# Token chunks gathered and transposed as 128x128 squares; RWKV state laid out by head pairs, its increments in four banks

**Trace summary.** How to read it: one execution, slowest core, us unless ns; L and a number is a source line. 1 busy time by engine, 2 the same in 40 slices (tenths; PEclk the granted TensorE clock), 3 DMA queues, 4 the chain that set the end, 5 groups by cost and what they waited for, 6 DMA issues and landing times.

```text
span 2457.5 us, 43511 instructions
## 1 busy us (share of the span) xinstructions
PE 2050.4 (83%) x18726; PEld 1479.9 (60%) x18726; DVE 870.7 (35%) x1344; ACT 424.7 (17%) x837; POOL 152.2 (6%) x143
## 2 busy tenths in 40 slices
PE   7999998988999999988899997676667766666765
PEld 6999866767776888877799994222222222222231
DVE  4565553175236439200354343222212222212222
ACT  2100011340112110111234432011101111110101
POOL 0000000001000011100146310000000000000000
PEclk9999998899997999999999998878888888888887
DMA  4555442235223445432376668999999999999996
GB/s 143 154 155 172 135 130 85 70 93 149 71 71 87 148 129 154 123 97 61 105 202 204 203 237 333 421 420 421 422 421 420 421 422 421 421 421 422 422 422 250
DMA packets 355479, 593.26 MB, mean 241 GB/s; under 512 B 16944, under 2 KB 302000, under 8 KB 304864
## 3 DMA queue, kind: packets, MB, share of 16 engines
q1 hardware_dynamic: 332432, 566.16, 62.1%
q10 hardware_dynamic: 21616, 21.29, 2.6%
q0 software_dynamic: 1280, 3.54, 0.6%
HBM read 587.10 MB, written 3.87 MB: 240 GB/s over the span
## 4 chain that ended last, share of the span: by engine, by line
PE 53%; DMA 33%; DVE 5%; DVEq 3%; issue 2%; ACT 1%; SPq 1%; ACTq 1%; POOL 0%; POOLq 0%
PE bank L1882 25%; DMA arena<-in_e_up 19%; DMA arena<-in_e_down 12%; PE bank L1907 10%; PE bank L1000 4%; PE bank L1578 3%; PE bank L1602 2%; DVE arena L588 1%; PE bank L887 1%; DVE arena L585 1%; DVEq L586 1%; SPq L1499 1%; PE bank L1920 1%; DVEq L633 1%; DVE arena L582 1%
## 5 line engine op out<-in xcount | busy, mean ns | idle before, releaser
L1882 PE MATMUL bank<-arena 128*128 128x256 f32 (+3 forms) x2944 | 681.9, 392 | 0.2 <-ACT arena L2004 0.2
L1882 PEld LDWEIGHTS bank<-arena 128*128 128x128 f32 (+2 forms) x2944 | 555.7, 191 | 119.5 <-issue 25.6
L1578 PE MATMUL bank<-arena 128*32 128x256 f32 x4096 | 306.1, 463 | 157.7 <-DMA arena<-in_e_up 156.8
L1780 DVE TENSOR_TENSOR arena<-arena,bank 128x512 f32<-128x512 f32 x264 | 169.7, 684 | 525.4 <-PE bank L1555 512.7
L1578 PEld LDWEIGHTS bank<-arena 128*32 128x32 f32 x4096 | 158.6, 132 | 327.1 <-DMA arena<-in_e_up 144.1
L1602 PE MATMUL bank<-arena 128*32 128x512 f32 x1024 | 171.5, 830 | 105.4 <-DMA arena<-in_e_down 105.0
L2004 ACT ACTIVATE arena<-bank 128x256 f32<-128x256 f32 (+5 forms) x211 | 81.7, 388 | 905.3 <-PE bank L1882 648.9
L1907 PE MATMUL bank<-tokens_upper,weights_upper 128*128 128x272 f32 (+3 forms) x624 | 181.4, 291 | 3.4 <-DVEq L2120 3.0
L1907 PE MATMUL bank<-tokens_lower,weights_upper 128*128 128x272 f32 (+3 forms) x624 | 181.0, 290 | 0.0
L1907 PE MATMUL bank<-tokens_upper,weights_lower 128*128 128x272 f32 (+3 forms) x624 | 180.7, 290 | 0.0
L1602 PEld LDWEIGHTS bank<-arena 128*32 128x32 f32 x1024 | 44.4, 145 | 208.6 <-issue 179.2
(11 more groups left out here) (350 smaller groups left out, 1711.4 us busy)
## 6 DMA issues: line engine op xcount, KB each, us to landing
arena<-in_e_gate SPq DMA_DIRECT2D x64, 2048.0 KB, 28.4
arena<-in_e_up SPq DMA_DIRECT2D x64, 2048.0 KB, 32.9
arena<-in_e_down SPq DMA_DIRECT2D x64, 2048.0 KB, 30.9
arena<-in_w_in SPq DMA_DIRECT2D x116, 1024.0 KB, 5.2
arena<-in_w_branch SPq DMA_DIRECT2D x24, 1024.0 KB, 5.5
arena<-in_w_out ACTq DMA_DIRECT2D x16, 1024.0 KB, 7.0
arena<-in_w_q_up SPq DMA_DIRECT2D x8, 576.0 KB, 3.9
arena<-in_w_kv_up SPq DMA_DIRECT2D x4, 1024.0 KB, 4.9
```

The lines of the kernel that those rows point to most:

```text
L1578: mm = pe.matmul(psum[2][32 * q:32 * q + 32, 0:256], XGT[:, b, jj, 32 * m:32 * m + 32], w[:, :, k, 128 * q:128 * q + 128], start=h == 0 an ...
L1780: v.tensor_tensor(h, h, psum[MIX[m]][:, :], ALU.add)
L1882: mm = pe.matmul(psum[m % 2][0:rows, 0:cols], lhs, rhs, start=first, stop=last)
```

**Starting point.**

- median of 3 runs: 2457.1 us (2454.02 to 2459.2)
- profiled execution, time: 2459.27 us
- its span: 2457.5 us
- granted clock of TensorE, mean: 0.912
- busy: TensorE, VectorE, ScalarE, GpSimd: 2050.4, 870.7, 424.7, 152.2 us
- matmuls: 18726
- stretch 590 to 720 us: TensorE busy, clock: 116.80 us, 0.97
- stretch 1005 to 1190 us: TensorE busy, clock, DMA share: 162.33 us, 0.97, 0.30
- chain of waits: TensorE, DMA, VectorE: 53%, 33%, 5%

**Computes.**

```python
# 272 tokens (16 meta + 256), D = 2048
def chunk_step(S, inp):                 # gated DeltaNet, per chunk and head
    u_n, w_n, attn_n, q_n, k_n, gl_n = inp
    v_new = u_n - w_n @ S
    o = q_n @ S + attn_n @ v_new
    S = S * gl_n + k_n.T @ v_new
    return S, o

def step(S, inp):                       # RWKV-7, per token and head
    r_t, w_t, k_t, v_t, a_t, b_t = inp
    sa = S @ a_t
    S = S * w_t + sa[:, None] * b_t + v_t[:, None] * k_t
    return S, S @ r_t

merged = gate_a * (y_a @ Wb0) + gate_b * (y_b @ Wb1) + gate_c * (y_c @ Wb2)
h = h + merged @ w_out
h = h + moe(rmsnorm(h))                 # 32 experts, 2 per token
```

**Patch.**

`STG` and `STR` are new staging tiles. GpSimd copies a chunk's 32 tokens of all heads next to each other, so that four heads of 128 (or eight of 64) fill a square of 128 by 128, and TensorE turns the square by one transpose. That puts heads 2i and 2i+1 side by side on the same 32 partitions, so the RWKV chain's layout follows: `quad(h)` is now by pairs, even and odd heads write to different banks, and the increments lie in four banks with one addition each. In the RWKV chain the next chunk's turns stand ahead of the merge block, as does ScalarE's `keep`. The turn of the normed output uses square transposes too.

```diff
+        STG = view(A_TAIL, 2, 8 * C)
+            def gathered(c):                                 # GpSimd, gated DeltaNet
+                if c:
+                    pool.wait_ge(k_tok, c)
+                pool.tensor_copy(STG.rearrange("p a (h t) -> p a h t", h=8), QK[:, 1:3, :, C * c:C * c + C]).then_inc(k_st, 1)
...
+                pe.wait_ge(k_st, c + 1)
                 for a in range(2):
-                    for h in range(8):
-                        at = 256 * a + 128 * (h // 4)
-                        mm = pe.matmul(psum[4][32 * (h % 4):32 * (h % 4) + 32, at:at + 128], QK[:, 1 + a, h, C * c:C * c + C],
-                                       ident, start=True, stop=True, tile_position=(0, 32 * (h % 4)))
+                    for q in range(GQ):
+                        at = 256 * a + 128 * q
+                        mm = pe.transpose(psum[4][:, at:at + 128], STG[:, a, 128 * q:128 * q + 128], ident)
...
+        STR = view(A_TAIL, 3, 8 * C)
         def quad(h):
-            return slice(32 * (h % 4), 32 * (h % 4) + 32)
+            return slice(32 * (h // 2 % 4), 32 * (h // 2 % 4) + 32)
+        def place_of(h):
+            return 2 * (h // 8) + h % 2
+        HEADS = [2 * i + s for s in range(2) for i in range(8)]
+        INC_BANK = (4, 5, 6, 7)
...
-                for h in range(RH):                          # tokens(c), RWKV
-                    i, q = h // 2, h // 4
-                    for j, src in enumerate((T3[half(h), i, t], XR[half(h), 1, i, t], XR[half(h), 2, i, t])):
-                        b, at = (psum[4], 128 * q + 64 * j) if j < 2 else (psum[3], 64 * q)
-                        mm = pe.matmul(b[quad(h), at:at + 64], src, ident[half(h), half(h)], start=True, stop=True,
-                                       tile_position=(64 * (h % 2), 32 * (h % 4)))
+                pe.wait_ge(r_stg, c + 1)
+                if c > 2:
+                    pe.wait_ge(r_yo, c - 2)
+                for j in range(3):
+                    for g in range(2):
+                        at = 256 * (j % 2) + 128 * g
+                        mm = pe.transpose(psum[2 + j // 2][:, at:at + 128], STR[:, j, 128 * g:128 * g + 128], ident)
                 mm.then_inc(r_tok, 1)
...
                 mm.then_inc(r_s0, 1)
+                if c + 1 < NC:
+                    tokens(c + 1)
                 merge_block(pe, FILL[c])
...
-                        mm = pe.matmul(psum[5 + 2 * ((h % 4) // 2)][half(h), 256 + 64 * q:320 + 64 * q],
-                                       BK[quad(h), c % 2, q, j, :], rhs, start=j == 0 and h < 4, stop=j == 1,
-                                       tile_position=(32 * (h % 4), 64 * (h % 2)), skip_group_check=True)
+                        mm = pe.matmul(psum[INC_BANK[h // 2 % 4]][half(h), 256 + 64 * (h // 8):320 + 64 * (h // 8)],
+                                       BK[quad(h), c % 2, q, j, :], rhs, start=j == 0 and h < 8, stop=j == 1,
+                                       tile_position=(32 * (h // 2 % 4), 64 * (h % 2)), skip_group_check=True)
                 mm.then_inc(r_up, 1)
                 if c:
                     if c > 1:
                         pe.wait_ge(r_yo, c - 1)
+                    pe.wait_ge(r_tk, min(c + 2, NC))
...
-                if c + 1 < NC:
-                    tokens(c + 1)
...
-                    for h in range(RH):                      # the normed output
-                        mm = pe.matmul(psum[4 + 2 * g + (h % 4) // 2][half(h), 128 * (c % 4) + 32 * (h // 4):128 * (c % 4) + 32 * (h // 4) + 32],
-                                       YD[quad(h), 4 * c + h // 4, :], ident[quad(h), quad(h)], start=True, stop=True,
-                                       tile_position=(32 * (h % 4), 64 * (h % 2)))
+                    for j in range(2):
+                        mm = pe.transpose(psum[4 + 2 * g + j][:, 128 * (c % 4):128 * (c % 4) + 128], YD[:, 4 * c + 2 * j:4 * c + 2 * j + 2, :].rearrange("p a b -> p (a b)"), ident)
...
-                act.activation(SR.rearrange("p a b -> p (a b)"), psum[6][:, 0:256], ACT.Copy).then_inc(r_sr, 1)
+                for s in range(2):
+                    mm = act.activation(SR[:, s:4:2], psum[6 + s][:, 0:128].rearrange("p (q n) -> p q n", q=2), ACT.Copy)
+                mm.then_inc(r_sr, 1)
+                if c + 1 < NC:
+                    keep(c + 1)
                 merge_evac(act, FILL[c])
...
-                for j in range(2):
-                    inc = psum[5 + 2 * j][:, 256:512].rearrange("p (q n) -> p q n", q=4)
+                for j in range(4):
+                    inc = psum[INC_BANK[j]][:, 256:384].rearrange("p (g n) -> p g n", g=2)
                     if c:
-                        v.tensor_tensor(S4[:, :, j], S4[:, :, j], inc, ALU.add)
+                        v.tensor_tensor(RS[:, j:8:4, :], RS[:, j:8:4, :], inc, ALU.add)
...
+            def gathered(c):                                 # GpSimd, RWKV
+                if c:
+                    pool.wait_ge(r_tok, c)
+                t = slice(C * c, C * c + C)
+                pool.tensor_copy(STR[:, 0].rearrange("p (h t) -> p h t", h=8), T3[:, :, t])
+                pool.tensor_copy(STR[:, 1:3].rearrange("p a (h t) -> p a h t", h=8), XR[:, 1:3, :, t]).then_inc(r_stg, 1)
...
+                    if u in FILL:
+                        for c in range(FILL.index(u) + 2 if u > U_CHAIN else 1, min(FILL.index(u) + 3, NC)):
+                            gathered(c)
                     pool.wait_ge(pev, M_MERGE + 2 * u + 2)
```

More of the change, by code:

```diff
@@ L308, in program @@
         ldm = sem("meta_tokens_loaded")
-        sq1, rc0 = sem("second_half_squared"), sem("token_reciprocals")
-        rt0, xn_act = sem("token_roots"), sem("second_half_normed")
+        sq1 = sem("second_half_squared")
+        rt0 = sem("token_roots")
         xn_ready = sem("tokens_normed")
@@ L356, in grow @@
             return GS_[:, j, :]
+        STG = view(A_TAIL, 2, 8 * C)
+        k_st = sem("gdn_tokens_gathered")
         def pool_gdn(pool):
+            def gathered(c):
+                if c:
+                    pool.wait_ge(k_tok, c)
+                pool.tensor_copy(STG.rearrange("p a (h t) -> p a h t", h=8), QK[:, 1:3, :, C * c:C * c + C]).then_inc(k_st, 1)
+            pool.wait_ge(s_silu, 1)
+            pool.wait_ge(l_n, 16)
+            gathered(0)
             pool.wait_ge(g_am, NC)
@@ L371, in pool_gdn @@
                              gdn_u.rearrange("(h c) (s t) -> h s c t", h=4, s=C)[h]).then_inc(d_ul, 16)
+            for c in range(1, NC):
+                gathered(c)
         RKV_EARLY, RKV_PREP = 2, 7
@@ L721, in program @@
         H2 = view(A_RING + 8192, 2, D)
-        r_lr = sem("lora_inputs")
+        STR = view(A_TAIL, 3, 8 * C)
+        r_lr, r_stg = sem("lora_inputs"), sem("rwkv_tokens_gathered")
         r_ksq, r_kss, r_krt = sem("kk_squared"), sem("kk_sums"), sem("kk_roots")
@@ L870, in pe_rest @@
                     for h in range(RH):
-                        at = 128 * (h // 4) + 64 * a
-                        mm = pe.matmul(psum[4 + c % 2][quad(h), at:at + 64], src[half(h), h // 2, t], RK[half(h), :, h // 2, t],
-                                       start=True, stop=True, tile_position=(64 * (h % 2), 32 * (h % 4)))
+                        b, at = psum[4 + 2 * (c % 2) + h % 2], 128 * (h // 8) + 64 * a
+                        mm = pe.matmul(b[quad(h), at:at + 64], src[half(h), h // 2, t], RK[half(h), :, h // 2, t],
+                                       start=True, stop=True, tile_position=(64 * (h % 2), 32 * (h // 2 % 4)))
                 mm.then_inc(r_a, 1)
@@ L881, in tokens @@
                     pe.wait_ge(r_tk, c)
-                t = slice(C * c, C * c + C)
-                for h in range(RH):
-                    i, q = h // 2, h // 4
-                    for j, src in enumerate((T3[half(h), i, t], XR[half(h), 1, i, t], XR[half(h), 2, i, t])):
-                        b, at = (psum[4], 128 * q + 64 * j) if j < 2 else (psum[3], 64 * q)
-                        mm = pe.matmul(b[quad(h), at:at + 64], src, ident[half(h), half(h)], start=True, stop=True,
-                                       tile_position=(64 * (h % 2), 32 * (h % 4)))
+                pe.wait_ge(r_stg, c + 1)
[5 more added lines that the diff above has]
+                        mm = pe.transpose(psum[2 + j // 2][:, at:at + 128], STR[:, j, 128 * g:128 * g + 128], ident)
                 mm.then_inc(r_tok, 1)
@@ L898, in pe_rest @@
                 for h in range(RH):
-                    q, o = h // 4, psum[6][quad(h), 64 * (h // 4):64 * (h // 4) + 64]
+                    o = psum[6 + h % 2][quad(h), 64 * (h // 8):64 * (h // 8) + 64]
                     if c:
-                        pe.matmul(o, SG[half(h), h // 2, t], RS[half(h), h // 2, :], start=h < 4, stop=False,
-                                  tile_position=(64 * (h % 2), 32 * (h % 4)), skip_group_check=True)
+                        pe.matmul(o, SG[half(h), h // 2, t], RS[half(h), h // 2, :], start=h < 8, stop=False,
```

(55 more changed lines are left out.)

**Outcome.** The kernel now needs 0.51% less time.

The kernel after takes 2444.5 us (median of 12 runs, 2438.64 to 2451.95) against 2456.93 us before (12 runs, 2450.66 to 2462.33). The ratio is 0.9949, with a 95% interval of 0.9934 to 0.9963: faster by 12.4 us, where 38 us were forecast and the range began at 2402 and ended at 2437.

What follows compares the result with a forecast made beforehand. The prediction took TensorE to set the pace, with small work between merge blocks paid in full. Savings of 27 us (eight chunks), 3 (first chunk), 5 (normed output's turn) and 3 (first chain) sum to 38: 2419 us, range 2402 to 2437.

Steps and rivals of the forecast that it cites:

- 3.4 us saved in each of eight chunks, 27 us: RWKV chain: with the token turns moved away, each merge block starts about 3.4 us earlier; eight chunks give 27 us.
- should mostly fall into the state wait: RWKV chain: TensorE's 2.50 us "issue" stall should mostly be hidden in its state wait, with 90 fewer small matmuls per chunk.
- The first chunk, 3 us forecast: RWKV chain's first chunk: its turns have nothing to hide behind, so the change saves another 3 us.
- the gathers run far ahead: GpSimd's gathers run far ahead, during the blocks, and should cost nothing.
- The turn of the normed output, 5 us forecast: Final turn: 7.1 us for 256 matmuls falls to 2.3 us for 16 squares, 5 us less.
- The first chain, 3 us forecast: First chain: squares replace small matmuls, saving perhaps 0.3 us a chunk, since ScalarE's copy then ends last; 3 us.

**Why the prediction was wrong.**

**The main cause of the outcome.** The change gains because TensorE issues far fewer small matmuls in the RWKV chain: 732 records and 13.6 us of its busy time less between the first merge block and the ninth. It gains only 8.2 us there, from 165.3 to 157.1 us, since most of the small matmuls had stood in the shadow of VectorE's state update. Without them TensorE waits 14.8 us in eight chunks for the state, and its idle time grows by 5.4 us in all, although stalls and a wait for ScalarE became shorter. The granted clock falls from 0.98 to 0.92, so that merge blocks of 10.5 us take up to 11.7.

**The step that failed: 3.4 us saved in each of eight chunks, 27 us; 8.2 us were measured.** The 3.4 us were the difference between one chunk before, 22.35 us, and a chunk after priced at 18.95 us.

- *The chunk before was not a typical one.* It ran from 1072.90 to 1095.25 and held a stall of 2.50 us in which TensorE waited for nothing the profile shows; it is also one of two in which the granted clock was lower (0.92 and 0.93, 1.00 in the other six). Eight like it would take 178.8 us. The eight take 165.3 us; from merge block to merge block they last between 17.55 and 23.04 us, as the stall comes or not. This is 13.5 of the missing 19 us. One of the prediction's prices came from the same slow moment: a group of 32 small matmuls at 0.79 us, which takes 0.65 us at full clock.
- *The clock was taken as fixed.* The eight chunks after take 157.1 us instead of 8 times 18.95, 151.6 us, the other 5.5 us. Matmuls of the identity that nobody reads, put into the wait, brought the granted clock from 0.92 to 0.97 and shortened the stretch by 5.0 us and the kernel by 8.8 us on the same chip (0.9895 of the kernel before, 0.9875 to 0.9916, against 0.9937, 0.9918 to 0.9957). In a first measurement of the same filling the clock was 0.99 and the stretch 148.8 us.

That the 18.95 us lie near what the filled kernel takes is partly luck. At full clock and without a stall a chunk after takes 17.58 us (18.76 less 1.18 by which its merge block was slow), and one before takes 18.98 us (19.14 less a stall of 0.16). So the saving proper is 1.4 us a chunk and not 3.4. As an estimate from these figures: eight times 1.4 are 11.2 us, the stalls became 5.7 us shorter, and the lower clock took 8.7 us of that back, which leaves the 8.2 us. Leaving 45 of the 48 turning matmuls of a chunk out of the kernel before, with nothing in their place, shortened the stretch by 15.3 us; the 7.0 us by which three of its merge blocks were slow included, it comes to some 22 us. The 27 us were not there to be had.

**The stall "should mostly fall into the state wait": partly.** It fell from 12.7 to 7.0 us. Most of what is left stands ahead of the outputs' last matmuls, on the way to VectorE's additions, and pushes the state back by what it lasts. What causes these stalls was not tried.

**The place ahead of the merge: not asked in the prediction, and no help.** The squares put back behind the outputs cut the wait for the state from 14.8 to 8.0 us and the stretch from 157.1 to 152.4 us.

**The first chunk, 3 us forecast: a loss.** From the end of the RWKV products to the first merge block it takes 109.5 us before, 116.0 after and 112.6 in a second profile of the same kernel. 3.3 us of it is the new order: between the first value products and the merge block stand now the next chunk's turns, which wait 1.46 us for GpSimd's second gather, held up behind its merge work, and take 1.5 us instead of 0.9 at the lower clock. The forecast that the gathers run far ahead held for all chunks but this one. The rest is a wait for GpSimd's queue, whose store of the inverse took 8.48 us to land in one profile of this kernel and 5.38 in the other. In the three profiles whose RWKV chain is as before it took 4.8 to 5.3 us, and in three more with the changed chain 7.7 to 8.1, so this loss is more often there than not; what sets it was not tried.

**The turn of the normed output, 5 us forecast: 3.6 us.** It takes 3.36 us instead of 6.98. Sixteen transposes were priced at 2.3 us by a row with a mean of 279 ns; here they follow a wait of 4.21 us, and their median is 421 ns.

**The first chain, 3 us forecast: right in size.** Alone it gives a ratio of 0.9986 (0.9966 to 1.0006), which doesn't tell it from nothing, and 3.1 us between its first and its last solve.

So 8.2 us in the chain, 3.6 behind it and about 3 in the first chain, less 3 to 6 us at the chain's head, make 8 to 12 us, beside the 12.4 us measured.

Of TensorE's transposes the Trainium skill states, in "TensorE: Matmul & The Clock Gate", Part 4, that the full clock does not engage for transpose mode, since it does not count as busy in the same way. The trace doesn't agree here: with the wait filled the chain's 54 squares have a median of 273 ns, against 421 ns unfilled, at a granted clock of 0.97. By that rule the squares themselves could have lowered the clock. No run here replaces them alone; but the clock also fell to 0.94 with the turns left out and no transpose in their place, and it stood at 0.97 and 0.99 with all squares in place and the wait filled, so idle time is enough as a cause without them. The same page, Part 1, states that the gate knows two levels, 1.2 and 2.4 GHz; the trace agrees in that the same small matmul of the chain takes 214 ns or 309 ns, and the same square 272 or 421 ns.

**What to carry to other kernels.**

Read the gain of a repeated stage from all its repetitions, first start to last, and not from one that a zoomed timeline happened to show: one stalled chunk multiplied by eight was 13.5 us of a 38 us forecast. Look up the granted clock of a row before it is used as a price. Small work that stands while another engine finishes is free, and taking it away can cost if the wait it leaves behind lowers TensorE's clock; in this kernel it paid to leave such work in the wait, or to put matmuls there that nobody reads. When work moves ahead of a long block, ask for the first round of it separately, where the engine that prepares it is still behind.

**What was not expected of the hardware.**

Short waits were enough to lower the granted clock of what follows, though not each time. In the kernel after, a wait of 1.77 us with no stall near it was followed by a merge block of 11.10 us, and waits of 1.84 us with a stall of 0.37 or 0.71 us ahead of them by blocks of 11.71 and 11.25 us; a wait of 1.87 us was followed twice by a block of 10.53 us, which is full clock. Waits of 1.1 to 1.3 us alone never made a block slow in the other kernels, and a stall of 2.07 us in the kernel before didn't either. What decides between these cases is open.

A kernel with 112 more matmul records in that stretch was faster by 8.8 us.
